# Eight experts' feed-forward in steps of 1792 columns, with turns by VectorE

## The edit

A step now covers 1792 columns, half an expert, for all of its tiles. A tile's 1792 columns lie in PSUM as four quarters of 448 on four groups of 32 partitions, one bank for each tile. The weights of gate and up come in four blocks of two depth slices by 1792 columns, and those of down in four blocks, in which each partition has 3584 neighbouring elements of 14 rows of the matrix; each block has 1.835 MB, in nine slots laid over the room of the eight. A block's slot is free when all tiles have used it. TensorE runs gate of a step, then the pending step's down products, then up; the blocks are loaded in that order. VectorE multiplies and then turns the hidden values itself, in squares of 32, into one of two pairs of buffers, and TensorE's turns and ScalarE's copies out of PSUM are gone. The products of gate's output with up are written over the gated values.

```diff
-HOMES = (0, 1, 2, 3, None, None, 4, 5)
+WIDE = 1792
+QUARTER = WIDE // 4
+ROWS_OF = WIDE // P
+WIDE_SLOT = 2 * WIDE
+WIDE_SLOTS = 9
...
-    per = D_EXP // 512
-    steps = [{"m": m, "groups": list(range(per * m + g, per * m + min(g + 2, per)))}
-             for m in range(EXPERTS) for g in range(0, per, 2)]
+    steps = [{"m": m, "s": s} for m in range(EXPERTS) for s in range(D_EXP // WIDE)]
...
-        steps[q][key] = [block((name, m, slice(k, k + deep), slice(c0, c0 + 512 * len(now))), P, deep, 512 * len(now))
-                         for k in range(0, KD, deep)]
-
-    def lower(i):
...
+        m, s = steps[q]["m"], steps[q]["s"]
+        steps[q][key] = [block((name, m, slice(k, k + 2), slice(WIDE * s, WIDE * s + WIDE)), P, 2, WIDE)
+                         for k in range(0, KD, 2)]
+
+    def lower(q):
+
+        m, s = steps[q]["m"], steps[q]["s"]
+        downs[q] = [block(("moe_w_down_2", m, s, j), P, 1, WIDE_SLOT) for j in range(4)]
...
     first_slot = len(blocks)
-    for q in range(len(steps) + 1):
-        late = steps[q - 1]["groups"] if q else []
-        if q < len(steps):
-            columns_in(q, "gate", "moe_w_gate_2")
-            columns_in(q, "up", "moe_w_up_2")
-        for i in late:
-            lower(i)
+    for q in range(len(steps)):
+        columns_in(q, "gate", "moe_w_gate_2")
+        if q:
+            lower(q - 1)
+        columns_in(q, "up", "moe_w_up_2")
+    lower(len(steps) - 1)
...
+        room_of = sb("slots", [P, (SLOTS + LATE) * SLOT])
+        slots = room_of[:, 0:SLOTS * SLOT].rearrange("p (i c) -> p i c", i=SLOTS)
+        late = room_of[:, SLOTS * SLOT:(SLOTS + LATE) * SLOT]
...
-        hidden = flat[:, 0:1024].rearrange("p (b s) -> p b s", b=2)
-        gated = flat[:, 1024:2048].rearrange("p (b s) -> p b s", b=2)
+        gated = flat[:, 0:3 * QUARTER].rearrange("p (c n) -> p c n", c=3)
...
-        hid_a = PT[:, 1, 0]
-        hid_b = PT[:, 1, 1]
+        turned_room = [PT[:, :, :, :, :].rearrange("p a j k n -> p (a j k n)")[:, 672 * i:672 * i + 672] for i in range(3)]
+        turned_room.append(flat[:, 3 * QUARTER:3 * QUARTER + 672])
...
+        def over_old(i):
+
+            low, high = WIDE_SLOT * i // SLOT, (WIDE_SLOT * (i + 1) - 1) // SLOT
+            return range(low, high + 1)
+
+        def freed_at(i):
+
+            return max((o - first_slot) % SLOTS if o < SLOTS else 3 for o in over_old(i))
+
+        wide_homes = sorted(range(WIDE_SLOTS), key=freed_at)
...
-                        src = w.rearrange("e (g p k) c -> p (e g) k c", p=P, k=4)[:, g, k0:k0 + ks.stop - ks.start, cs]
+                        src = w.rearrange("e (s p k) c -> p (e s) (k c)", p=P, k=ROWS_OF)[
+                            :, ks:ks + 1, WIDE_SLOT * cs:WIDE_SLOT * cs + WIDE_SLOT]
...
                             [16 - h0, P, 384])).then_inc(*lane.tick(line_stored, ("line_stored",), by=16))
-                if slot_before(n) is None:
-                    sp.wait_ge(*lane.of(("used", memory_read)))
-                    sp.wait_ge(*lane.of(("turned", odd, len(stages[odd][1]["units"]) - 1, 1)))
-                    sp.wait_ge(*lane.of(("normed", odd, len(stages[odd][1]["sets"]) - 1)))
+                if first_slot + WIDE_SLOTS <= n:
+                    sp.wait_ge(*lane.of(("used", n - WIDE_SLOTS)))
+                elif first_slot <= n:
+                    for old in over_old(slot_at(n)):
+                        if old < SLOTS:
+                            sp.wait_ge(*lane.of(("used", first_slot - SLOTS + (old - first_slot) % SLOTS)))
+                    if over_old(slot_at(n))[-1] >= SLOTS:
+                        sp.wait_ge(*lane.of(("used", memory_read)))
+                        sp.wait_ge(*lane.of(("turned", odd, len(stages[odd][1]["units"]) - 1, 1)))
+                        sp.wait_ge(*lane.of(("normed", odd, len(stages[odd][1]["sets"]) - 1)))
                 elif n >= SLOTS:
...
+            def wide_columns(q, w, rings):
+
+                m, tiles = steps_of[q]["m"], TILES[steps_of[q]["m"]]
+                x = xs[side(m) % 2][:, :, columns_of(m)]
+                banks = wide_bank[w, q] = [(r, *bank(lane, r)) for r in rings[0:tiles]]
+                for j, block_n in enumerate(steps_of[q][w]):
+                    v = slot(block_n)
+                    for k in (2 * j, 2 * j + 1):
+                        for c, (r, b, n) in enumerate(banks):
+                            if k == 0:
+                                pe.wait_ge(*emptied(lane, r, n))
+                            for i in range(4):
+                                last = pe.matmul(b[TILE * i:TILE * i + TILE, 0:QUARTER], x[:, k, TILE * c:TILE * c + TILE],
+                                                 v[:, k % 2, QUARTER * i:QUARTER * i + QUARTER], start=(k == 0),
+                                                 stop=(k == KD - 1))
+                            read = [("used", block_n)] if k % 2 and c == tiles - 1 else []
+                            if k == KD - 1:
+                                last.then_inc(*lane.tick(filled[r], ("full", r, n), *read))
+                            elif read:
+                                last.then_inc(*lane.tick(down_done, *read))
+
+            def wide_down(q, downs):
+
+                m, s = steps_of[q]["m"], steps_of[q]["s"]
+                if s == 0:
+                    sums_bank[m] = [bank(lane, "x") for _ in range(TILES[m] - 1)]
+                    for _, n in sums_bank[m]:
+                        pe.wait_ge(*emptied(lane, "x", n))
+                turned = turned_of(q)
+                pe.wait_ge(*lane.of(("wide_turned", q)))
+                products = []
+                if TILES[m] == 3:
+                    for row in range(0, ROWS_OF, 2):
+                        for o in range(2):
+                            products += [(0, j, c, row + o, half) for j, (c, half) in enumerate(((0, 0), (1, 0), (2, 0), (2, 1)))]
+                        products += [(1, j, c, row + o, 1) for j, (c, o) in enumerate(((0, 0), (1, 0), (0, 1), (1, 1)))]
+                else:
+                    for row in range(ROWS_OF):
+                        products += [(0, j, c, row, half) for j, (c, half) in enumerate(((0, 0), (1, 0), (0, 1), (1, 1)))]
+                home = [(2 * row + half) // 7 for _, _, _, row, half in products]
+                finals = {max(i for i, p in enumerate(products) if p[0] == a): a for a in range(TILES[m] - 1)}
+                for i, (a, j, c, row, half) in enumerate(products):
+                    b, n = sums_bank[m][a]
+                    if home[i] not in home[:i]:
+                        slot(downs[q][home[i]])
+                    at = 512 * ((2 * row + half) % 7)
+                    before = [p for p in products[:i] if p[0:2] == (a, j)]
+                    behind = [p for p in products[i + 1:] if p[0:2] == (a, j)]
+                    last = pe.matmul(b[TILE * j:TILE * j + TILE, :], turned[row // 7][:, row % 7, TILE * c:TILE * c + TILE],
+                                     slot_view(downs[q][home[i]])[:, 0, at:at + 512], start=(s == 0 and not before),
+                                     stop=(s == turns_of_expert - 1 and not behind))
+                    read = [] if home[i] in home[i + 1:] else [("used", downs[q][home[i]])]
+                    read += [("wide_down", q)] if i == len(products) - 1 else []
+                    if s == turns_of_expert - 1 and i in finals:
+                        last.then_inc(*lane.tick(x_full, ("full", "x", n), *read))
+                    elif read:
+                        last.then_inc(*lane.tick(down_done, *read))
...
-                for q in range(len(steps) + 1):
-                    late = steps[q - 1]["groups"] if q else []
-                    if q == len(steps):
-                        down(late[0])
...
+                for q in range(len(steps)):
+                    m = steps[q]["m"]
                     pe.wait_ge(*lane.of(("xg", m)))
-                    tiles(q, *rounds[0])
+                    wide_columns(q, "gate", "dds")
                     for done in scattered_at(q):
                         scatter(done)
-                    early = 2 if many or len(late) < 2 or q == len(steps) - 2 else 1
-                    for r in rounds[1:early]:
-                        tiles(q, *r)
                     for g in gathered_at(q):
                         gather(g)
                     for g in [0] if q == 0 else gathered_at(q):
                         turn_weights(g)
-                    if len(late) == 2:
-                        down(late[0])
-                    for r in rounds[early:]:
-                        tiles(q, *r)
-                    if q == len(steps) - 1:
-                        turn_hidden(q, 0)
-                        down(late[-1])
-                        continue
-                    if late:
-                        down(late[-1])
-                    turn_hidden(q, 0)
-                    if many and not one:
-                        turn_hidden(q, 1)
```

(133 more changed lines are left out.)

71 lines of the change are left out of this document (8 added, 63 removed).

## The computation

```python
def moe_swiglu(x, w_router, w_gate, w_up, w_down):
    logits = (x @ w_router).astype(jnp.float32)
    top_val, top_idx = lax.top_k(logits, TOP_K)
    top_w = jax.nn.softmax(top_val, axis=-1)
    gate = jnp.einsum('bsk,bske->bse', top_w,
                      jax.nn.one_hot(top_idx, N_EXPERTS, dtype=jnp.float32)).astype(x.dtype)
    y = jnp.zeros_like(x)
    for e in range(N_EXPERTS):          # 8
        h = jax.nn.silu(x @ w_gate[e]) * (x @ w_up[e])     # (1024 x 3584) each
        y = y + gate[..., e:e + 1] * (h @ w_down[e])       # (3584 x 1024)
    return y
```

## The kernel as it stood

| what | before |
|---|---|
| median of 3 runs (lowest to highest) | 2275.15 us (2270.38 to 2275.35) |
| the profiled execution's own time | 2271.75 us |
| its span in the profile | 2270.0 us |
| TensorE matmul, busy | 2193.4 us (97%) |
| TensorE weight load, busy (overlaps) | 1325.3 us (58%) |
| VectorE / ScalarE, busy | 782.7 us / 370.2 us (34% / 16%) |
| moved by the DMA engines | 564.53 MB, 249 GB/s over the span |
| mean granted TensorE clock | 0.985 |

### Profiler output for the unedited kernel

One profiled execution on the slowest core, in us unless ns is written; L12 is line 12 of the kernel. 1 busy time (PEld: TensorE's weight loads), 2 busy tenths in 40 slices (PEclk: granted clock), 3 DMA queues, 4 the chain that ended last, 5 costly groups with the idle time before them and its releaser, 6 DMA issues. The chain is left out here.

```text
span 2270.0 us, 35234 instructions
## 1 busy us (share of the span) xinstructions
PE 2193.4 (97%) x15079; PEld 1325.3 (58%) x15079; DVE 782.7 (34%) x1734; ACT 370.2 (16%) x950; POOL 109.1 (5%) x187
## 2 busy tenths in 40 slices
PE   8999999999999999999999999999999999989996
PEld 5879964879984766799557775333333233323332
DVE  3346763444783532367532524101110011101012
ACT  1421001241000251200012622100110011000000
POOL 3221000010000020100000200000000000000000
PEclk9999999999999999999998998999999999999998
DMA  9625244874336273342537262999999999999995
GB/s 315 228 84 184 75 172 176 167 229 149 128 118 235 68 255 130 104 167 94 191 111 266 64 232 108 370 362 413 414 411 414 411 413 410 414 411 413 408 415 224
DMA packets 174566, 564.53 MB, mean 249 GB/s; under 512 B 8808, under 2 KB 24360, under 8 KB 167112
## 3 DMA queue, kind: packets, MB, share of 16 engines
q1 hardware_dynamic: 164952, 536.92, 62.8%
q0 software_dynamic: 9456, 25.31, 3.9%
HBM read 554.60 MB, written 7.60 MB: 248 GB/s over the span
## 5 line engine op out<-in xcount | busy, mean ns | idle before, releaser
L2828 DVE TENSOR_TENSOR proj<-proj,ps_d 64x512 f32<-64x512 f32 (+2 forms) x32 | 22.1, 689 | 550.1 <-PE ps_d L1607 301.6
L1607 PE MATMUL ps_d<-slots,N 128*32 128x512 f32 x1440 | 180.4, 593 | 6.3 <-DMA slots<-in_moe_w_up 2.8
L1607 PE MATMUL ps_d<-slots,hT 128*32 128x512 f32 x1344 | 166.9, 595 | 8.4 <-DMA late<-in_moe_w_up 7.8
L1123 PE MATMUL ps_a<-hT,slots 128*128 128x256 f32 (+1 forms) x768 | 144.0, 349 | 1.9 <-ACT hT L1897 1.5
L1123 PEld LDWEIGHTS ps_a<-hT,slots 128*128 128x128 f32 x768 | 127.2, 193 | 19.0 <-issue 5.6
L1607 PEld LDWEIGHTS ps_d<-slots,N 128*32 128x32 f32 x1440 | 50.9, 110 | 112.3 <-issue 107.7
L1607 PEld LDWEIGHTS ps_d<-slots,hT 128*32 128x32 f32 x1344 | 47.1, 110 | 109.0 <-issue 107.1
L1098 PE MATMUL ps_a<-slots,hT 128*128 128x512 f32 (+4 forms) x288 | 101.5, 511 | 2.4 <-ACT hT L1897 2.4
L2116 ACT ACTIVATE PT<-ps_a 128x512 f32<-128x512 f32 x44 | 25.1, 596 | 411.2 <-PE ps_a L1699 411.0
L1655 PE MATMUL ps_x<-slots,PT 128*32 128x512 f32 x672 | 88.4, 593 | 0.0
L1676 PE MATMUL ps_x<-slots,PT 128*32 128x512 f32 x672 | 78.4, 611 | 4.4 <-DMA slots<-in_moe_w_down 4.3
(11 more groups left out here) (496 smaller groups left out, 3529.7 us busy)
## 6 DMA issues: line engine op xcount, KB each, us to landing
slots<-in_moe_w_gate SPq DMA_DIRECT2D x42, 2048.0 KB, 21.8
slots<-in_moe_w_up SPq DMA_DIRECT2D x42, 2048.0 KB, 21.9
slots<-in_moe_w_down SPq DMA_DIRECT2D x41, 2048.0 KB, 18.9
slots<-in_ffn_w_gate_up SPq DMA_DIRECT2D x20, 2048.0 KB, 10.4
late<-in_moe_w_gate SPq DMA_DIRECT2D x14, 2048.0 KB, 19.7
late<-in_moe_w_up SPq DMA_DIRECT2D x14, 2048.0 KB, 23.4
late<-in_moe_w_down SPq DMA_DIRECT2D x14, 2048.0 KB, 19.9
slots<-in_ffn_w_down SPq DMA_DIRECT2D x10, 2048.0 KB, 7.8
```

The lines of the kernel that those rows point to most:

```text
L1123: last = pe.matmul(b[:, f * S + tokens.start:f * S + tokens.stop], v[:, k, part["c"] + P * f:part["c"] + P * f + P], lhs[:, k, tokens], st ...
L1607: last = pe.matmul(b[TILE * j:TILE * j + TILE, :], x[:, k, TILE * c:TILE * c + TILE], views[w][:, k % deep, 512 * h:512 * h + 512], start= ...
L2828: post(dve.tensor_tensor(hidden[low:high, half, :], gated[low:high, half, :], b[low:high, :], ALU.mult), *marks, *([("free", r, n)] if m = ...
```

## Timing with the edit

Change in run time: -1.1%.

The new kernel takes 2248.55 us (median of 4 runs, 2245.06 to 2251.24) and the kernel before, on the same chip, 2275.25 us (4 runs): a ratio of 0.9887, 95% interval 0.9868 to 0.9906. The profiled execution took 2247.88 us with a span of 2246.0 us, 24 us less than the span before.

What follows compares the result with a forecast made beforehand. The prediction took the weight transfers to bound the kernel where the change acts, with the loss on the path at the experts' start. Its sum was 2275 - 13 - 3 + 1 = 2260 us, 8 in 10 between 2248 and 2273.

Steps and rivals of the forecast that it cites:

- 13 us gained at the start of the experts: Experts' start: of about 24 us lost after 1400 us, about 11 us stay lost, so 13 us are gained.
- 3 us by longer rows of the weights: Expert weight transfers: larger rows (7 KB for 4 KB or 2 KB) may give some 3 us of 820.
- 1 us given back at the end: End of the experts: the last block is larger, 1 to 2 us back, entered as 1 us in the sum.
- transfers bound the kernel from 1500 to 2200 us: 1500 to 2200 us: DMA saturated at 409 to 414 GB/s, so work saved on TensorE is mostly off the path.
- the old kernel loses about 24 us at the start: After 1400 us: slots are full and return late, in bursts, so about 24 us of transfer time are lost.
- the new kernel would still lose 11 us of it: Experts' start: first block read in 4.6 us, then a slot every 4.6 us; with gather and switch 11 us lost.
- The way to slower: Expert stage: 1.5% less per second costs 12 us, VectorE waits eat the start's gain; about 2287 us; slower by over 0.3%: 0.13.

## Review

### Why the prediction was right, and which term was off

The forecast was 2260 us, between 2248 and 2273: 13 us gained at the start of the experts, 3 us by longer rows of the weights, 1 us given back at the end. Measured were 2248.55 us, half a microsecond inside the lower end, with nearly 27 us gained by the medians and 24 by the profiles. The forecast named what gives the gain, but for TensorE's own speed at the start; that the time came out inside the range is in part luck, since the longer rows were put 12 to 13 us too low and the start 5 to 6 us too high. With the rows at what they measured and the start left at 13 us the same sum gives about 2247 us, outside it.

**The main cause**, 15 to 16 us of the gain, is the length of the pieces in which gate and up are read. With 7168 bytes for 4096 or 2048 the same bytes come in 31501 fewer packets, and the fully busy DMA engines move 421 GB/s in place of 412. With those pieces cut in two the rate was back at 411 GB/s and the kernel took 2262.57 us; with as many transfers but long pieces it took 2247.59 us. That is 15.0 us, and 16.1 us of the stage that runs from the experts' first product to the landing of their last up block. The remaining 8 us of that stage were gained in its first 100 us: 346 GB/s for 310 are 3.6 MB more, 8.6 us at 421 GB/s.

**That transfers bound the kernel from 1500 to 2200 us** was right. With about 26 us of products added for TensorE in the second to eighth expert the kernel took 2247.56 us, no longer than without them, though TensorE was then busy for 683.86 of 700 us. Its relief from the turns, which VectorE took over, was not worth its time after 1500 us.

**That the old kernel loses about 24 us at the start** was right: 310 GB/s over the experts' first 100 us where 413 are possible leave (1 - 310/413) x 100 = 24.9 us unused.

**That the new kernel would still lose 11 us of it, a gain of 13**, was too good: 346 of 421 GB/s leave 17.8 us, a gain of 7. The mechanism held: the first slot came back 4.2 us earlier and the next ones evenly. But the forecast timed the first products at full speed. The first 16 took 3.21 us where the same 16 took 1.79 a little later; the granted clock was 0.59 from 1380 to 1400 us and 0.80 from 1400 to 1410 us, so TensorE began the experts at the lower of its two levels, and the first slot came back 7.1 us after the first product, not 4.6. This was partly the luck of the profiled execution: with six slots in place of nine and the same order of products TensorE opened at the higher level, the first 48 products took 4.5 us, as forecast, and the first 100 us moved 359 GB/s. The pause while TensorE gathers the next tokens also shows: 1460 to 1470 us moved 219 GB/s.

**What the start depends on** was put as early release of the slots alone. With gate and up summed tile by tile, so that a step's blocks come free together late, the first 100 us still moved 335 GB/s; the loss there is 2.6 us, or up to 5.7 us if TensorE's clock at the opening is allowed for. Some 18 us of extra products in the first expert made the stage 14.9 us longer. So until the first expert is done TensorE's own speed decides how soon slots return, and the turns and partly filled rounds that it lost are on the path there. That they account for the rest of the gain at the start is inferred from this, not measured alone.

**The term that was off** is "larger rows of the weights may give some 3 us of 820". The mechanism was named and its size was off by a factor of five: 15 to 16 us. The forecast worked it out from no row, and the DMA share in the profile could not show it: the share reads 1.02 at 411 GB/s and 1.01 at 421. The count of packets on the page would have been the place to start.

**That the end would give back 1 to 2 us** was about right: from the last up block's landing to the end of the span it is 38.6 us for 37.7. The reason given, a larger last block, is not what the rows show. A block has 1.835 MB for 2.097; what is new in the tail is a wait of 2.72 us of TensorE for VectorE's last multiplication and turns.

**The way to slower** (rows that move 1.5% less per second, and waits for VectorE's turns) did not come. The new rows move 2% more, and in the middle of the stage TensorE waits for no engine but the DMA engines; only the last step shows the wait of 2.72 us.

### What to carry to other kernels

When the DMA engines are busy all the time, look at what they deliver, not at their share: count the packets of the weights, and try longer contiguous pieces; here the step from 3584 to 7168 bytes, for two thirds of the bytes, was worth 2.4% of the rate. Work that is taken off another engine is worth its time only where that engine still sets when buffers come free, here in the first of eight experts. Interleave the tiles over each block, so that every block is released as soon as possible; holding four blocks to the end of a step made the transfers run dry and lengthened the end, 11.9 us in all.

### What the runs showed of the hardware

The length of a piece had a price at lengths where none was looked for. Halving gate's and up's pieces from 7168 to 3584 bytes added 32768 packets, 2048 for each of 16 engines, and cost 15.0 us of the kernel, 7.3 ns for each packet on an engine; by the rates alone (352 MB at 411 and at 421 GB/s) it is 20 us, 10 ns. From the kernel before to the new one it is 31501 packets and 16 us, 8 ns. The runs do not tell a price for each packet from a dependence on length by another way.

The Trainium skill, "DMA: Bandwidth & Descriptors", section "Why small descriptors are slow (HBM only)", names a fixed overhead of about 3 cycles for each packet. By its sum (32 bytes a cycle, and 3 cycles for the packet) 7168 bytes take 227 cycles in one piece and 230 in two, 1.3% more, or 0.9% over all the weights, of which gate and up are two thirds (an estimate from that page's figures); the runs show 2.4%, the same way and more. Section "Measured (HBM→SBUF, 128 partitions, SWDGE, issued from GpSimd)" of the same page of the Trainium skill puts the floor of a 4 KB transfer at about 10.5 ns per packet. That is the whole time of a short packet on GpSimd's queue and not what a packet adds, so it sets no value for the 7 to 10 ns measured here on SyncE's queue; no run here times such short packets by themselves. The "Specifications" of that page of the Trainium skill give 512 bytes as the least transfer for line rate; here the weights moved at a rate 2.4% lower with gate and up in pieces of 3584 bytes than in pieces of 7168, so the measurement decides against reading that as the end of the matter.

The rate hardly depended on how far the queue was filled: with gate landing 16.8 us after its issue in place of 28.6 (six slots in place of nine, one run) the engines still moved 419 GB/s for 421.
